# First tile's search on ScalarE and GpSimd alone; tile and halo folds summed apart, half a round later; counts above the value taken from failed thresholds

**Trace summary.** The page is one execution under the profiler, slowest core; times in us unless marked ns, Lnnn a source line. Parts: engine busy times, 40 slices in busy tenths (PEclk is TensorE's granted clock), DMA queues, the critical chain, the costliest instruction groups (busy, mean ns, idle before and its releaser), DMA issues.

```text
span 625.6 us, 10082 instructions; the slowest of 8 cores (616.7 to 625.6 us)
## 1 busy us (share of the span) xinstructions
PE 546.8 (87%) x3757; PEld 479.2 (77%) x3757; DVE 468.7 (75%) x1045; ACT 328.8 (53%) x592; POOL 102.7 (16%) x69
## 2 busy tenths in 40 slices
PE   3898998788849763699899997999999999999994
PEld 3898885466637642587678887899999999999993
DVE  3599689978997898898867755647776777677684
ACT  2465447864424557355446544636455555555444
POOL 1000000003410123003000002622123332233300
PEclk9998999979998996899999989899999999999898
DMA  7971030021101400001100000453456555565301
GB/s 239 288 268 68 1 135 0 5 65 39 65 35 68 167 4 1 0 1 39 64 1 1 2 2 34 106 206 128 149 198 190 187 176 171 187 202 160 110 2 68
DMA packets 18337, 59.87 MB, mean 96 GB/s; under 512 B 2800, under 2 KB 3696, under 8 KB 18160
## 3 DMA queue, kind: packets, MB, share of 16 engines
q1 hardware_dynamic: 18288, 59.22, 28.9%
HBM read 58.17 MB, written 1.05 MB: 95 GB/s over the span
## 4 chain that ended last, share of the span: by engine, by line
PE 63%; DVE 26%; ACT 4%; issue 3%; DMA 2%; SPq 1%; DVEq 0%; ACTq 0%
PE ps L558 10%; PE ps L559 9%; PE ps L560 9%; DVE junk L1497 4%; PE ps L731 4%; PE ps L939 3%; PE ps L940 3%; PE ps L941 3%; PE ps L824 3%; PE ps L841 2%; PE ps L842 2%; DMA xq<-in_xq 2%; PE ps L648 2%; DVE cnt L1508 2%; PE ps L590 2%
## 5 line engine op out<-in xcount | busy, mean ns | idle before, releaser
L590 PE MATMUL ps<-wckR,xraw 128*128 128x192 f32 x256 | 50.5, 358 | 15.8 <-DVE wckR L1338 10.6
L731 PEld LDWEIGHTS ps<-junk,identB 128*128 128x128 bf16 x544 | 32.8, 102 | 40.1 <-DVE junk L1497 39.3
L731 PE MATMUL ps<-junk,identB 128*128 128x128 bf16 x544 | 39.6, 228 | 25.3 <-DVE junk L1497 25.0
L841 PE MATMUL ps<-pt,cL 128*128 128x256 f32 x192 | 52.6, 307 | 7.9 <-DVE pt L1734 7.9
L590 PEld LDWEIGHTS ps<-wckR,xraw 128*128 128x128 f32 x256 | 46.6, 210 | 16.1 <-issue 13.9
L1191 ACT ACTIVATE pt<-ps 128x512 fp32r<-128x512 f32 x48 | 28.8, 600 | 49.0 <-PE ps L824 49.0
L842 PE MATMUL ps<-pt,cH 128*128 128x256 f32 x192 | 48.4, 285 | 0.0
L509 POOL TENSOR_TENSOR wL<-wraw,wH 128x1024 fp32r<-128x1024 f32 x13 | 31.3, 2421 | 95.7 <-DVE scB L1625 47.2
L1734 DVE TENSOR_TENSOR pt<-ps,pt 128x512 fp32r<-128x512 f32 x48 | 33.1, 689 | 18.2 <-ACT pt L1191 17.9
L841 PEld LDWEIGHTS ps<-pt,cL 128*128 128x128 f32 x192 | 37.4, 195 | 9.4 <-DVE pt L1734 8.6
L984 ACT ACTIVATE wH<-wraw 128x1024 fp32r<-128x1024 f32 x33 | 34.7, 1057 | 17.9 <-PE ps L560 17.9
(11 more groups left out here) (375 smaller groups left out, 1722.9 us busy)
## 6 DMA issues: line engine op xcount, KB each, us to landing
rawK<-in_w_up SPq DMA_DIRECT2D x25, 512.0 KB, 4.2
wraw<-in_w_up SPq DMA_DIRECT2D x19, 512.0 KB, 4.3
xraw<-in_x_keys SPq DMA_DIRECT2D x16, 512.0 KB, 8.8
wraw<-in_w_in SPq DMA_DIRECT2D x12, 512.0 KB, 3.3
rawK<-in_w_down SPq DMA_DIRECT2D x12, 512.0 KB, 4.1
wraw<-in_w_down SPq DMA_DIRECT2D x10, 512.0 KB, 4.1
wraw<-in_w_o SPq DMA_DIRECT2D x4, 512.0 KB, 3.5
rawK<-in_w_o SPq DMA_DIRECT2D x4, 512.0 KB, 7.8
```

Of the source, the lines that this page charges most:

```text
L590: ins = T.matmul(key_bank(t), key_tokens(t)[:, k], wckR[:, k], start=(k == 0), stop=(k == KT - 1))
L731: T.matmul(ps[:, 6, 0:P], identB[:], junks[1][:, i * P:(i + 1) * P], start=(i == 0), stop=(i == NT - 1))
L841: T.matmul(out, cL[:, t], both, start=(t == 0), stop=False)
```

**Old kernel.**

- median of 3 runs: 625.37 us (623.59 to 633.1)
- the profiled execution: 627.37 us
- its span, slowest core (7): 625.6 us
- spans of all cores: 616.7 to 625.6 us
- PE, DVE, ACT, POOL busy: 87%, 75%, 53%, 16% of the span

**Computes.**

```python
def block(args):
    ql, qi, wi, qpos = args
    rel = jax.nn.relu(jnp.einsum("bqid,bsd->bqis", qi, k_idx).astype(jnp.float32))
    score = jnp.einsum("bqi,bqis->bqs", wi.astype(jnp.float32), rel)
    admissible = key_chunk[None, :] <= (qpos // CHUNK)[:, None]
    score = jnp.where(admissible[None], score, -jnp.inf)
    vals, idx = lax.top_k(score, n_top)          # n_top = 256 of up to 2048 keys
    ...
    return jnp.einsum("bqhk,bqkc->bqhc", p, c_sel)
```

**Patch.** Tile 0's chain leaves VectorE: ScalarE's sign sums go to a column of `early_signs` for each round, and GpSimd makes `early_drop` and `early_bias` from it, two operations on 128x1 elements a round. The 18 window operations and the `stage_low` ones become a generator, of which GpSimd takes one step behind each update, from rounds given by `staged_by`: the window operations in rounds 7 to 24, seven `stage_low` in rounds 25 to 31, five behind the loop. The folds get a bank and a semaphore each. VectorE's round becomes: two masks of tile 1; sum and `passed` of the halo's fold of the round before; the halo's mask; `base`; sum and `passed` of tile 1's fold. All counts are kept in `cnts`, and `taken_above` takes the count above the value as the greatest count that failed its threshold, in four small VectorE operations; `larger` and its two rounds go. `ROUNDS` becomes 32, and side steps 14 in 5 rounds for 13.

```diff
@@ -167,13 +167,14 @@
...
-        cand, drop, cnt, least = [sb(n, [P, 3], F32) for n in ("cand", "drop", "cnt", "least")]
+        cand, drop, least = [sb(n, [P, 3], F32) for n in ("cand", "drop", "least")]
+        cnts, fails = sb("cnts", [P, 32, 3], F32), sb("fails", [P, 16, 3], F32)
...
-        early_bias, early_signs = sb("early_bias", [P, 1], F32), sb("early_signs", [P, 1], F32)
-        eqH = sb("eqH", [P, 1], F32)
+        early_bias, early_signs = sb("early_bias", [P, 1], F32), sb("early_signs", [P, 32], F32)
+        eqH, early_drop = sb("eqH", [P, 1], F32), sb("early_drop", [P, 1], F32)
...
         SIDE_STEPS = {"u": KT, "q": KT, "pool": 2, "ql": 2}
-        ROUNDS = 34
+        ROUNDS = 32
-            return 13 * (n + 1) // 5
+            return 14 * (n + 1) // 5
...
@@ -513,8 +515,7 @@
-            pool.wait_ge(invc_loaded, 16)
-            used = Count()
+            used, rounds = Count(), Count()
...
-            for m, win in enumerate(WINDOWS):
-                pool.wait_ge(u_ready, m + 1)
-                src, free, reach = uT[:, m], [p0[:], p1[:]], 0
-                for sh in [d for d in (1, 2, 4, 8) if d < win]:
...
-                G_.tensor_tensor(uT[:, m, :, POOL_HALO:], out, uT[:, m, :, POOL_HALO:], ALU.subtract).then_inc(pooled, 1)
-                pool.wait_ge(pooled, m + 1)
-            for kind, m in SIDE:
...
+            def staged_by(n):
+
+                return 2 + max(side_round(n), 5 + 2 * n if n < 8 else 12 + n)
+
+            def window_sums():
+
+                for m, win in enumerate(WINDOWS):
+                    while rounds.n < staged_by(m):
+                        yield
+                    pool.wait_ge(invc_loaded, 16)
+                    pool.wait_ge(u_ready, m + 1)
+                    src, free, reach = uT[:, m], [p0[:], p1[:]], 0
+                    for sh in [d for d in (1, 2, 4, 8) if d < win]:
+                        reach += sh
+                        link(G_.tensor_tensor(free[0][:, :, reach:], src[:, :, reach:], src[:, :, reach - sh:USEG - sh], ALU.add))
+                        src, free = free[0], free[::-1]
...
+                        yield
+                    out = free[0][:, :, POOL_HALO:]
+                    link(G_.tensor_tensor(out, src[:, :, POOL_HALO:], invc[:, m], ALU.mult))
+                    yield
+                    G_.tensor_tensor(uT[:, m, :, POOL_HALO:], out, uT[:, m, :, POOL_HALO:], ALU.subtract).then_inc(pooled, 1)
+                    pool.wait_ge(pooled, m + 1)
+                    yield
+                for kind, m in SIDE:
+                    if kind == "pool":
+                        while rounds.n < staged_by(8 + m):
+                            yield
+                        stage_low(mixL[:, 4 + m].rearrange("p s n -> p (s n)"), mixH[:, 4 + m].rearrange("p s n -> p (s n)"))
+                        yield
...
+            work = window_sums()
+            for top, first in ((14, 1), (15, 16)):
+                for bit in range(top, -1, -1):
+                    r = first + top - bit
+                    pool.wait_ge(early_counted, r + 1)
+                    link(G_.tensor_scalar(early_drop[:], early_signs[:, r:r + 1], least[:, 0:1], float(1 << bit), ALU.is_lt, ALU.mult))
+                    G_.tensor_scalar(early_bias[:], early_bias[:], -float(1 << (bit - 1)) if bit else 0.0, early_drop[:], ALU.add,
+                                     ALU.add).then_inc(early_ready, 1)
+                    rounds.up()
+                    pool.wait_ge(early_ready, rounds.n)
+                    next(work, None)
+            for _ in work:
+                rounds.up()
@@ -728,11 +762,12 @@
                 for i in range(NT):
                     if i % KT == 0:
                         pe.wait_ge(masked, made_masks.up())
-                    T.matmul(ps[:, 6, 0:P], identB[:], junks[1][:, i * P:(i + 1) * P], start=(i == 0), stop=(i == NT - 1))
+                    ins = T.matmul(ps[:, 6, 0:P], identB[:], junks[1][:, i * P:(i + 1) * P], start=(i == 0), stop=(i == NT - 1))
+                ins.then_inc(folded, 1)
                 pe.wait_ge(masked, made_masks.up())
                 for i in range(HKEYS // P):
-                    ins = T.matmul(ps[:, 6, P:2 * P], GB[:], junks[2][:, i * P:(i + 1) * P], start=(i == 0), stop=(i == HKEYS // P - 1))
-                ins.then_inc(folded, 1)
+                    ins = T.matmul(ps[:, 7, 0:P], GB[:], junks[2][:, i * P:(i + 1) * P], start=(i == 0), stop=(i == HKEYS // P - 1))
+                ins.then_inc(folded_halo, 1)
@@ -1111,8 +1146,8 @@
                         stage_out(n, 1.0, qlH[:, m].rearrange("p s n -> p (s n)"))
                     yield
 
-            def sign_sum(data, bias):
-                A.activation(junks[0], data, ACT.Sign, bias=bias, accum_out=early_signs[:]).then_inc(early_counted, 1)
+            def sign_sum(r, data, bias):
+                A.activation(junks[0], data, ACT.Sign, bias=bias, accum_out=early_signs[:, r:r + 1]).then_inc(early_counted, 1)
@@ -1127,14 +1162,17 @@
 
 
             act.wait_ge(lg_free, len(INDEX))
-            sign_sum(halves(0, 1), above_zero[:])
+            sign_sum(0, halves(0, 1), above_zero[:])
             act.wait_ge(rows_turned, 1)
             A.activation(his[0], halves(0, 1), ACT.Copy, scale=turn_up[:, 0:1]).then_inc(his_turned, 1)
             work = lower_halves()
             for k in range(ROUNDS - 1):
                 rounds.up()
-                act.wait_ge(early_ready, k + 1)
-                sign_sum((his if k < 16 else los)[0], early_bias[:])
+                if k in (0, 15):
+                    act.wait_ge(early_start, 1 + k // 15)
+                else:
+                    act.wait_ge(early_ready, k)
+                sign_sum(k + 1, (his if k < 15 else los)[0], early_bias[:])
                 next(work, None)
             rounds.up()
...
-            act.wait_ge(masked, 3 * 17 + 1)
+            act.wait_ge(masked, 3 * 16 + 1)
@@ -1486,69 +1524,64 @@
...
+                r = folds.n
                 dve.wait_ge(folded, folds.up())
-                link(V.tensor_reduce(cnt[:, 1:3], ps[:, 6, 0:2 * P].rearrange("p (r n) -> p r n", r=2), AXIS_X, ALU.add))
-
-            def to_counts(into):
-
-                dve.wait_ge(early_counted, 1 + early_posted.n)
-                V.tensor_scalar(into[:, 0:1], early_signs[:], 0.5, 0.5 * KEYS[0], ALU.mult, ALU.add)
-                late_counts()
-                link(V.tensor_copy(into[:, 1:3], cnt[:, 1:3]))
-
-            def early_change(scale):
-
-                link(V.tensor_scalar(drop[:, 0:1], early_signs[:], least[:, 0:1], scale, ALU.is_lt, ALU.mult))
-
-
-            def search(data, top):
-                early_post(V.memset(early_bias[:], 0.5 - (1 << top)))
+                link(V.tensor_reduce(cnts[:, r, 1:2], ps[:, 6, 0:P], AXIS_X, ALU.add))
+                return cnts[:, r]
+
+            def halo_sum():
+
+                r = halo_folds.n
+                dve.wait_ge(folded_halo, halo_folds.up())
+                link(V.tensor_reduce(cnts[:, r, 2:3], ps[:, 7, 0:P], AXIS_X, ALU.add))
+                return cnts[:, r]
+            def passed(j, cnt, into, bit):
+                return mark(V.tensor_scalar(into[:, j:j + 1], cnt[:, j:j + 1], least[:, j:j + 1], float(1 << bit), ALU.is_ge, ALU.mult))
+
+            def taken_above(first, n):
+
+                seen, fail = cnts[:, first:first + n], fails[:, 0:n]
+                link(V.tensor_scalar(seen[:, :, 0], early_signs[:, first:first + n], 0.5, 0.5 * KEYS[0], ALU.mult, ALU.add))
+                link(V.tensor_tensor(fail, seen, need[:].unsqueeze(1).to_broadcast([P, n, 3]), ALU.is_lt))
+                link(V.tensor_tensor(fail, fail, seen, ALU.mult))
+                link(V.tensor_reduce(taken[:], fail.rearrange("p n j -> p j n"), AXIS_X, ALU.max))
+
+
+            def search(data, top, updates):
+                V.memset(early_bias[:], 0.5 - (1 << top)).then_inc(early_start, 1)
                 V.memset(above[0][:], 0.0)
                 link(V.memset(bases[0][:], float(1 << top)))
-                steps = (None, None)
+                tile_step = halo_step = None
                 for bit in range(top, -1, -1):
                     half = float(1 << (bit - 1)) if bit else 0.0
                     now, then = (top - bit) % 2, (top - bit + 1) % 2
-                    make_masks(data, bases[now], above[now], steps=steps)
-                    dve.wait_ge(early_counted, 1 + early_posted.n)
-                    early_change(float(1 << bit))
-                    early = V.scalar_tensor_tensor(early_bias[:], early_bias[:], -half, drop[:, 0:1], ALU.add, ALU.add)
-                    if bit:
-                        early_post(early)
-                    else:
-                    steps = [mark(V.tensor_scalar(above[then][:, j:j + 1], cnt[:, j:j + 1], least[:, j:j + 1], float(1 << bit),
-                                                  ALU.is_ge, ALU.mult)) for j in (1, 2)]
-                dve.wait_ge(dve_step, steps[1])
```

(36 more changed lines are left out.)

42 lines of the change are left out of this document (16 added, 26 removed).

**Outcome.** Change in run time: -1.3%.

The changed kernel takes **0.9873** of the time before, 95% interval 0.9831 to 0.9915: 1.3% faster, 616.8 us as the median (614.6 to 618.9). In some executions of either kernel two or more cores ran at a lower granted clock and the time was some per cent longer; they are left out of these times and ratios, four of seven here. The unaltered kernel, run again later, gave 0.9867 (0.9778 to 0.9956). The profiled execution takes 618.94 us, its span is 617.2 us on core 5.

A forecast was written before the change was run, and what follows sets the result against it. The search loop's 2.72 us round, VectorE and TensorE's folds by turns, was taken as the bound. Searches -4.9 and counts -3.5 give -8.4 us: 617.0 us from 625.4 (profiled execution 619.0), range 611.0 to 623.0.

The forecast's parts named there:

- The new round: VectorE's search round: 2.47 us for 2.72, 2.64 or 2.59 with three TensorE side steps; rounds sum to 79.3 us.
- thin cover of tile 1's fold: In VectorE's new round: tile 1's fold is ready at 1.8 us, VectorE reaches it at 1.89, 0.1 us to spare.
- rival 5: Tile 1's sum in VectorE's round waits for its fold after all: 6 us worse, 623 us; chance 0.08.
- The low clock: First two rounds of each search: TensorE at half clock after idling, 3.7 us less 0.2, so 3.5 added.
- GpSimd beside the masks: Searches: 25 window and stage_low operations delay VectorE by 4.2 us, 62 small operations by 0.8; 5.0 in all.
- the last sum: Behind each search loop: the halo's last sum now costs 0.55 us twice, 1.1 in all.
- Tile 0's chain: ScalarE's sign sum and GpSimd's update each round: 2.08 us with small operations at 0.25, 2.6 with masks; it hides.
- rival 2: Tile 0's chain bounds the search at 2.88 us a round, small operations at 0.6: 619 to 622 us; chance 0.15.
- rival 4: GpSimd's update is locked out by masks, 1.19 us per small operation, 3.5 a round: slower, 636 us; chance 0.05.
- Counts above the value: Behind both searches: taken_above at 0.95 us replaces larger at 2.67, saving 1.7 each time, -3.5 us in all.
- Of those five are left in either order: Before attention's first logits: five stage_low remain after the searches before and after the change, ending no later against VectorE.
- Behind it everything shifts alike: Behind attention's start: later work moves with the earlier gain, so the whole -8.4 us arrives.

The follow-up runs named there:

- e8: Changed kernel with GpSimd's early_drop made twice ahead of each update, lengthening tile 0's chain: searches 86.2 us for 89.4, ratio to before 0.9843.
- e3: Changed kernel with the three masks together and one sum of 256 as before, tile 0's chain still on GpSimd: searches 89.3 us, ratio to before 0.9850.
- e1: Kernel before with only taken_above in place of larger (32 rounds, 14 side steps in 5): searches 94.1 us for 92.8, ratio to before 0.9874.
- e2: Changed kernel with tile 0's chain back on VectorE and GpSimd's old order, sums apart: searches 95.4 us, ratio to before 0.9952.
- e11: Changed kernel with GpSimd's window or stage_low step waiting for the halo's fold: searches 92.3 us, ratio to before 0.9892.
- e7: Changed kernel with 26 of GpSimd's 30 window and stage_low operations done twice: searches 92.5 us, ratio to before 0.9877.

**Why the prediction was right, and where it was not.**

- **The new round** (2.47 on VectorE): 2.46, with the sum of 128 at 0.28 to 0.29 for 0.29, and rounds with three side steps at 2.65 for 2.64. The thin cover of tile 1's fold held; rival 5 is out. But of the last ten rounds, forecast at 2.47, core 5 has two; the others take 2.78 to 3.17.
- **The low clock** (3.5): on core 5 the first two rounds take 6.62 and 7.50 us, 3.6 over four of 2.64. It varies by core: search 1 takes 41.4 us on four and 42.9 to 43.2 on the others.
- **GpSimd beside the masks** (5.0, as 4.2 and 0.8): mis-sized. What is left of core 5's 89.9 us from the first masks, less 79.3 of rounds, 3.6 of clock and 1.1 of the last sum, is 5.9. The count was wrong: 30 operations and not 25 fall in the searches, since tile 0's chain "gains on" VectorE, as the prediction says itself, and the five behind GpSimd's loop come before `cand` as well; the two rounds beside them take 2.99 and 2.87 us on core 5 for 2.46. The price hangs on the place: 0 to 0.52 us for a step at tile 1's masks, where I took 0.07 to 0.26. The searches therefore give 3.9 us (94.1 on core 7 before, 90.2 on core 5), 3.4 by the medians, for the 4.9 predicted.
- **Tile 0's chain** (2.08 us, small operations 0.25): 2.13 us, small ones 0.30 where nothing disturbs them. It hides; rivals 2 and 4 are out, and e8 shows that even 2.6 us don't cost. GpSimd is locked out at times (`early_drop` at 0.80 in e3), but far under rival 4's 1.19.
- **Counts above the value** (-3.5): 3.26 to 1.53 and 4.50 to 2.60, together -3.6.
- **"Of those five are left in either order" and "Behind it everything shifts alike"**: this step failed. From `need` to the first logits it takes 7.59 us for 9.02, since the last five `stage_low` no longer stand beside `need`, `eqA` and the scan: -1.4, which the prediction had at nothing. e1 and e2 have it too, in GpSimd's old order, so it comes with the second `larger`, whose sign sum held ScalarE's copies: the counts are worth -5.0 and not -3.5. The rows were there to be read: the earlier trace rows show the 0.65 of `need`, which the prediction used as the price of a collision and not as one that the change removes.

By terms that is -3.9 - 3.6 - 1.4 = -8.9 for -8.4. From the end of the scores to the logits core 5 gains 9.6, behind them 2.1, and before that stretch it is 3.3 late, which the change doesn't touch: 8.4 in all. (The 0.7 between 9.6 and 8.9 lie ahead of the first search, in a stretch that takes 6.6 to 8.0 us by core in both kernels.) That the total was hit to 0.2 us is chance: a gain in the searches forecast 1.0 too large, one behind them that was not forecast, and a slowest core that lost 3.3 and gained 2.1 elsewhere; the median core gains 10.0.

The rule of the Trainium skill (SBUF — State Buffer, "Who interferes with whom"), that a VectorE operation in a two-port mode and a GpSimd operation exclude each other for a whole instruction, agrees with the pairs above: in e11 the first mask takes 1.05 us for 0.55, over the step beside it, and the second its usual 0.53. As a reason against this change it weighed little: 94 of 248 pairs are lengthened for 32 before, by 3.5 us a core for 2.7. Open is why the kernel with the counts alone reaches the same device time, though its median core is 3.2 us slower: none of its cores has the spell of low clock behind attention in its profile and two of the changed kernel's have it, which is worth some 4 us to the slowest, and what decides that wasn't tried. So it isn't shown that the moved chain and the parted sums make the device time shorter than the counts alone do; that they make the search shorter is.

**What to carry to other kernels.**

Price an operation that excludes another engine's by where in the round it falls and not by its count alone: taken at 0.17 us on average, it was 0 to 0.52 by place. A looser round (2.65 us with 0.54 idle) with fewer lengthened masks came out even with a tighter one (2.46 with none), so look where the neighbour's work goes before tightening a round. When an operation is taken out, list what stood behind it in its engine's order, here ScalarE's last copies, and when side work is brought forward, bring its producers too. A loop that gains on its partner carries the work that hangs on it to another place: ask where it will be at the end.

**What the runs showed of the hardware that was not expected.**

- A GpSimd operation on 128x1 that reads and computes takes 0.30 us undisturbed, 0.80 beside three masks; a `stage_low` that starts 0.3 us ahead of a pair of masks costs it 0.17, one that starts 0.04 behind costs 0.51, one at 0.7 to 0.9 behind nothing.
- Two loops on different engines whose operations exclude each other can fall into step without being tied: in the first search of e3 56 of 72 steps of GpSimd started at the same place of the round, and in e8 the step lay ahead of the masks in 139 of the 150 pairs that had one near.
- 31 more small GpSimd operations, in e8, made the searches 3.2 us shorter and the stretch to the logits 0.7, no more than it scatters; 26 more long ones, in e7, made the searches 3.1 us longer and that stretch 5.0.
